# Streaming expert weights: the gate-and-up matrix in two pieces of 4 MB instead of four of 2 MB

### Which function is being tuned?

```python
def expert_block(args):
    xb, e = args                                   # rows of tokens sent to expert e
    gu = xb @ w_gu[e] + b_gu[e]                    # w_gu[e]: 1024 x 2048, 8 MB
    gate, up = gu[:, :D_EXPERT], gu[:, D_EXPERT:]
    gate = jnp.minimum(gate, SWIGLU_LIMIT)
    up = jnp.clip(up, -SWIGLU_LIMIT, SWIGLU_LIMIT)
    hid = (up + 1.0) * (gate * jax.nn.sigmoid(SWIGLU_ALPHA * gate))
    return hid @ w_down[e] + b_down[e]             # w_down[e]: 1024 x 1024, 4 MB
```

### What does the change do?

The gate-and-up matrix comes as two pieces (0 and 1) of 4 MB, each with four k-steps, in which a partition's data is one run of 32 KB in HBM (before: 16 KB). The down matrix stays as two pieces of 2 MB, now 2 and 3. Only piece 0 has two slots (4 MB in `ring`, 4 MB in `heads`). TensorE waits for a load, and gives a slot back, once per four k-steps in place of two. The waits ahead of the first fills are regrouped: the load of the former piece 3, which waited for nothing, is now part of piece 1.

```diff
-NPIECE = 6
-AHEAD = 2
+NPIECE = 4
+AHEAD = 1
 PIECE = 2 * SLOT
...
         def piece(s):
-            flat_ = ringf if s < NPIECE else heads
-            o = (s if s < NPIECE else s - NPIECE) * PIECE
-            return flat_[:, o:o + PIECE]
+            flat_, o, n = ((ringf, 0, 2), (ringf, 2, 2), (ringf, 4, 1), (ringf, 5, 1), (heads, 0, 2))[s]
+            return flat_[:, o * PIECE:(o + n) * PIECE]
...
                 if not (isinstance(ii, int) and (p == 0 or k < AHEAD)):
                     sp.wait_ge(piece_used[s], piece_done(k, p, ii))
-                if k < 4:
-                    src = gu_rows[bass.ds(e, 1), k // 2, :, (k % 2) * PIECE:(k % 2 + 1) * PIECE]
-                else:
-                    src = down_rows[bass.ds(e, 1), k - 4]
+                src = gu_rows[bass.ds(e, 1), k] if k < 2 else down_rows[bass.ds(e, 1), k - 2]
                 sp.dma_start(piece(s), one(src)).then_inc(piece_loaded[s], 16)
...
-            for k, released in ((3, ()), (0, (mix_used[0][0], mix_used[0][2])), (1, (mix_used[1][0], mix_used[1][2])),
-                                (2, (mix_used[0][1], mix_used[1][1])), (4, (out_used[0], out_used[1])),
-                                (5, (out_used[2], out_used[3]))):
+            for k, released in ((0, (mix_used[0][0], mix_used[0][2], mix_used[1][0], mix_used[1][2])),
+                                (1, (mix_used[0][1], mix_used[1][1])), (2, (out_used[0], out_used[1])),
+                                (3, (out_used[2], out_used[3]))):
                 for s_ in released:
-                    sp.wait_ge(s_, 1 if k >= 4 else KT // 2)
+                    sp.wait_ge(s_, 1 if k >= 2 else KT // 2)
                 fill_piece(k, 0, 0)
...
                 for k in (0, BIAS, *range(1, KT)):
-                    s = piece_slot(k // 2, p)
-                    if k != BIAS and k % 2 == 0:
-                        pe.wait_ge(piece_loaded[s], 16 * piece_fills(k // 2, p, ii) + 16)
+                    s = piece_slot(k // 4, p)
+                    if k != BIAS and k % 4 == 0:
+                        pe.wait_ge(piece_loaded[s], 16 * piece_fills(k // 4, p, ii) + 16)
...
-                    if k != BIAS and k % 2:
+                    if k != BIAS and k % 4 == 3:
                         ins.then_inc(piece_used[s], 1)
...
                 for f in range(FT):
-                    s = 4 + f // 4
+                    s = 2 + f // 4
...
-                dve.wait_ge(piece_used[3], 2 + it)
+                dve.wait_ge(piece_used[1], 2 + it)
```

More of the change, by code:

```diff
@@ L971, in turn @@
                             else:
-                                c0 += (k % 2) * SLOT
+                                c0 += (k % 4) * SLOT
                                 lhsT, rhs = xT[:, k % 4, k // 4, :], piece(s)[:, c0:c0 + 512]
```

### What did one profiled run look like?

The page is one execution under the profiler, slowest core; times in us unless marked ns, Lnnn a source line. Parts: engine busy times, 40 slices in busy tenths (PEclk is TensorE's granted clock), DMA queues, the critical chain, the costliest instruction groups (busy, mean ns, idle before and its releaser), DMA issues.

```text
span 1504.7 us, 17388 instructions
## 1 busy us (share of the span) xinstructions
PE 1405.9 (93%) x6798; PEld 736.7 (49%) x6798; DVE 430.2 (29%) x1051; ACT 218.2 (15%) x477; POOL 34.1 (2%) x35
## 2 busy tenths in 40 slices
PE   7999799999799989999999999999999999999997
PEld 6888688888688642333333333333333233332332
DVE  4577544443000132131131131122113112211312
ACT  1443222221000000011011011011101101110111
POOL 0000001100000000000000000000000000000000
PEclk9999899999899979999999999999999999999999
DMA  7460422421645537999999999999999999999993
GB/s 268 148 224 33 178 98 77 145 74 71 253 167 232 230 133 300 425 429 428 429 427 430 427 430 427 430 427 429 428 429 427 429 428 429 428 428 429 428 429 135
DMA packets 58047, 474.63 MB, mean 315 GB/s; under 512 B 17968, under 2 KB 22464, under 8 KB 28192
## 3 DMA queue, kind: packets, MB, share of 16 engines
q1 hardware_dynamic: 57008, 472.37, 75.8%
q10 hardware_dynamic: 1008, 1.84, 0.4%
HBM read 471.55 MB, written 2.64 MB: 315 GB/s over the span
## 4 chain that ended last, share of the span: by engine, by line
PE 55%; DMA 38%; DVE 4%; ACT 1%; issue 1%; SPq 0%; POOLq 0%; POOL 0%; DVEq 0%; ACTq 0%
DMA ring<-moe_gu 37%; PE PS L974 16%; PE PS L587 12%; PE PS L996 5%; PE PS L728 3%; PE PS L693 3%; PE PS L683 2%; PE PS L880 2%; PE PS L911 1%; PE PS L706 1%; PE PS L948 1%; PE PS L780 1%; DMA ring<-w_gates 1%; PE PS L917 1%; PE PS L642 1%
## 5 line engine op out<-in xcount | busy, mean ns | idle before, releaser
L974 PE MATMUL PS<-ring,cqk 128*64 128x512 f32 x1536 | 346.0, 598 | 40.9 <-DMA ring<-moe_gu 25.3
L974 PEld LDWEIGHTS PS<-ring,cqk 128*64 128x64 f32 x1536 | 105.1, 137 | 278.2 <-issue 220.6
L996 PE MATMUL PS<-ring,cv 128*64 128x512 f32 x1024 | 226.8, 595 | 0.0
L1784 DVE TENSOR_SCALAR og<-PS 128x512 f32<-128x512 f32 x32 | 22.1, 691 | 699.3 <-PE PS L974 699.3
L587 PE MATMUL PS<-xnT,ring 128*128 128x256 f32 x896 | 211.7, 389 | 8.3 <-DMA ring<-w_gates 8.3
L587 PEld LDWEIGHTS PS<-xnT,ring 128*128 128x128 f32 x896 | 170.2, 195 | 31.7 <-DMA ring<-w_gates 8.7
L996 PEld LDWEIGHTS PS<-ring,cv 128*64 128x64 f32 x1024 | 70.7, 137 | 135.1 <-issue 127.9
L974 PE MATMUL PS<-heads,cqk 128*64 128x512 f32 x512 | 116.9, 598 | 11.1 <-ACT og L1241 11.1
L1231 ACT ACTIVATE thv<-og 128x512 f32<-128x512 f32 x32 | 20.2, 630 | 549.8 <-DVE og L1784 549.8
L1772 DVE TENSOR_TENSOR h<-h,PS 128x512 f32<-128x512 f32 x132 | 81.8, 682 | 8.1 <-PE PS L948 8.1
L974 PEld LDWEIGHTS PS<-heads,cqk 128*64 128x64 f32 x512 | 33.9, 136 | 93.1 <-issue 67.8
(11 more groups left out here) (245 smaller groups left out, 1104.3 us busy)
## 6 DMA issues: line engine op xcount, KB each, us to landing
ring<-moe_gu SPq DMA_DIRECT2D x96, 2048.0 KB, 23.9
ring<-moe_down SPq DMA_DIRECT2D x64, 2048.0 KB, 21.7
heads<-moe_gu SPq DMA_DIRECT2D x32, 2048.0 KB, 22.5
ring<-w_gdn SPq DMA_DIRECT2D x20, 1024.0 KB, 6.7
ring<-w_rg SPq DMA_DIRECT2D x8, 1024.0 KB, 10.2
ring<-w_gates SPq DMA_DIRECT2D x8, 1024.0 KB, 4.9
ring<-w_bg SPq DMA_DIRECT2D x8, 1024.0 KB, 5.2
ring<-w_gdn SPq DMA_DIRECT2D x8, 512.0 KB, 4.5
```

Source lines behind the costliest of these rows:

```text
L974: ins = mm(PS[half * CAP:(half + 1) * CAP, bank_, :], lhsT, rhs, start=(k == 0), stop=(k == KT - 1))
L996: ins = mm(PS[half * CAP:(half + 1) * CAP, DN, :], hidT[:, f % 4, f // 4, :], piece(s)[:, (f % 4) * D + half * 512:(f % 4) * D + (half + 1 ...
L1784: v.tensor_scalar(eg_, bank(0), LIMIT, None, ALU.min).then_inc(*S.ends("g", it))
```

### What were the times without the change?

| | before |
|---|---|
| median of 3 runs | 1506.55 us |
| the profiled execution's own time | 1506.57 us |
| span of its trace | 1504.7 us |
| TensorE matmul busy (PE) | 1405.9 us, 93% |
| VectorE busy (DVE) | 430.2 us, 29% |
| HBM read | 471.55 MB |
| chain of waits: PE / DMA | 55% / 38% |
| of it, loads of the gate-and-up matrix | 37% |

### What happened to the run time?

The edit hardly moved the run time (+0.16%).

Over 20 runs each, the kernel after takes 1510.57 us (1506.56 to 1511.35) and the kernel before 1507.92 us (1503.77 to 1508.99). The ratio is 1.0016, with a 95% interval of 1.0009 to 1.0023: slower by 2.4 us, clear of the noise, and less than 0.2% (the interval reaches 0.23%). Single runs of one kernel fall into groups some 2 us apart, which go with the mean granted clock (0.979, 0.980 or 0.981 to 0.982), so a median of five or six runs can be off by 1 to 2 us and the differences between stretches of the traces are the finer measure.

The account below looks back on a forecast made before the run. The prediction took the weight stream to bound the expert loop, with TensorE close behind. From 1506.6 us it added 3.6 us at the start and 3.6 at the end, took off 2.5 for the rate: 1511 us, range 1504 to 1516.

Parts of the forecast that it names:

- What bounds the loop: In the expert loop: the weight stream sets the pace, 29.4 us per expert at 429 GB/s, with TensorE close behind.
- TensorE's own turn: In the expert loop: TensorE's work for one expert takes about 28.1 us when it need not wait for weights.
- The edge at the start: At the loop's first load: the first gate-and-up slot is released one quarter matrix later, delaying everything streamed afterwards, +3.6 us.
- The edge at the end: At the last expert waiting for data: 7.2 us of matmuls follow its final gate-and-up landing instead of 3.6, +3.6 us.
- A continuous stream between the edges: Inside the loop: the single 4 MB slot frees about 7 us after landing, its refill due 19.6 us after; no cost.
- The rate: In the weight stream: 32 KB runs halve the packets of two thirds of the bytes, saving 0.3% of 900 us, 2.5 us.
- The sum and the chances: Whole kernel: 1511 us, with chances of 0.15 for faster, 0.28 for within 0.2%, 0.57 for slower.
- The other side: In the loop: about 100 ns fixed cost per packet, so the stream outruns TensorE, about 1485 us; faster got 0.15.

### Why was the prediction right in its sum and where a term was off?

The main cause of the outcome: the coarser pieces cost 7.1 us at the two ends of the weight stream, and the longer runs gave back 4.5 us of it. With the 4 MB pieces and 16 KB runs the kernel took 1515.48 us against 1507.14 us before (ratio 1.0048); with 32 KB runs in the same slots it is 1510.57 us against 1507.92 us (ratio 1.0016).

**What bounds the loop.** The prediction said that the weight stream sets the pace and TensorE follows closely. In the trace after, the DMA share is 1.00 to 1.01 in the loop, and TensorE still waits about 1 us ahead of the last gate-and-up landing of a turn (1.02 us at 1449.70 us). The traces bear this out, and so does the kernel before with its first load of the loop held back by 3.6 us and nothing else moved: it took 3.3 us more at the end, which would not be so if TensorE had bounded the loop. The forecast of 28.1 us for TensorE's own turn holds as well: in the trace before, expert 30's turn lasts from 1436.36 to 1465.64 us, 29.3 us with 1.15 us of waiting for data in it.

**The edge at the start.** Forecast: +3.6 us, because the first slot is given back a quarter matrix later. The first load of the loop came 10.6 us after expert 0's first matmul in place of 7.2 us: +3.4 us. That delay put alone into the kernel before gave +3.3 us (1510.40 against 1507.14 us). This step held.

**The edge at the end.** Forecast: +3.6 us, because twice the matmuls stand behind the last landing that is waited for. The time from there to the end went from 55.5 to 59.2 us: +3.7 us. With nothing changed in the kernel before but that TensorE waits for the third and the fourth quarter of the matrix together, the same stretch became 59.0 us, and the time rose by a ratio of 1.0033 (1.0020 to 1.0046). This step held too.

**A continuous stream between the edges.** Forecast: the second half matrix, which has only one slot of 4 MB, gets it back in time for its refill; and that its first load, ahead of the loop, can no longer start partly early does no harm. With 4 MB slots and 16 KB runs the stretch from the loop's first load to the last wait for data was 874.9 us, against 875.0 us before; and ahead of the loop's first load the queues stood still from 560 us on, more than 8 us before the first matmul that uses these weights. This held.

**The rate.** This is the term that was mis-sized. The prediction took 2.5 us off, 0.3% of 900 us. It had no row that priced the length of a run, though it took one for that: the stretch from 500 to 540 us, read as one of shorter runs at 366 GB/s per full share. Nearly all of its bytes moved in runs of 16 KB, the length that the loop has. These are the queues' rows of the kernel before for that stretch (packets, MB, share of 16 engines):

```profile
q1 hardware_dynamic: 481, 7.09, 46.9%
q10 hardware_dynamic: 192, 0.66, 5.5%
```

The 7.09 MB moved in packets of 16 KB, and only the 0.66 MB in packets of 4 KB. Half of these 16 KB packets took 611 ns or less, no more than in the loop; the first ones of a load that meets an idle queue took up to 1959 ns, and they lower the rate. So the 2.5 us had no measured ground, and that their size came within a factor of two is luck.

Measured: 4.5 us off the stretch between the edges (875.0 to 870.5 us), and 344.50 MB in place of 342.60 in the same 800 us, 0.55%. With the queue always full (600 to 1400 us) a 32 KB packet took 1217.0 ns and two of 16 KB 2 x 614.7 ns, so a packet that is saved is worth 12.4 ns (13 ns over the whole execution). The 7680 large packets of the stretch between the edges, over 16 engines, give 480 x 12.4 = 6.0 us. Packets also overlap slightly less (a share of 100.4% in place of 100.6%, some 1.8 us of 875), which leaves about 4 us, near the 4.5 us measured. This account of where the gain arises is only worked out, not shown by a run; that it belongs to the longer runs is shown. With one load of 4 MB per half matrix but runs of 16 KB the stretch was again 875.0 us, so the gain is that of the runs and not of fewer loads.

The Trainium skill, page "DMA: Bandwidth & Descriptors", section "Where 436 GB/s comes from", puts the ceiling of the ports at 435.2 GB/s. The traces agree as far as they go: 342.60 MB in 800 us are 428 GB/s and 344.50 MB are 431 GB/s, below that ceiling (single slices of 20 us of the trace after read up to 442 GB/s). By the page's number, no length of run could have brought more than about 1.6%; this last figure is an estimate from that number.

**The sum and the chances.** Against the 1506.6 us of the kernel before that it started from, the prediction saw +4.7 us before rounding; with the rate sized as measured it would have been 3.6 + 3.6 - 4.5 = +2.7 us, and +2.4 us was measured. That the predicted 1511 us lies so near the measured 1510.57 us is in part luck: the kernel before came out at 1507.92 us over 20 runs, 1.3 us above the start of the sum, and this made up for most of the rate term's miss. The largest chance, 0.57, was given to slower by over 0.2%; the measured 0.16% lies inside the band that got 0.28. The larger gain in rate moved it there.

**The other side.** The rival forecast was a fixed cost of 100 ns per packet, got from the same stretch of 500 to 540 us, which would have ended near 1485 us. It is refuted: the cost is 12 to 13 ns. The lower rate of that stretch came from its first packets behind an idle queue and, for a small part, from the packets of 4 KB.

### What carries over to other kernels?

In this loop, which a stream bounds, the grain of the pieces cost nothing in the middle and its full price at the two ends: the first release after the buffers are full, and the work behind the last landing that is waited for. Price both from the trace by the work that one piece feeds, here 3.5 us each for a quarter matrix, and the rate by megabytes per stretch with full queues, not by the share in a half-empty one. A finer first and last piece with long runs between them would be the next thing to weigh; it was not tried here.

### What did the runs show of the hardware that was not expected?

Loads over 64 of the 128 partitions ran at half rate. With each half matrix fetched by two such loads and the runs still 32 KB, the stream fell from 431 to about 210 GB/s while they ran, with the engines still shown 91% busy, a 32 KB packet took 2499 ns in place of 1221 ns, and the kernel 2336.47 us in place of 1510.57 us. The first load covered partitions 0 to 63 and the second 64 to 127, one behind the other in the same queue.

The Trainium skill, page "SBUF — State Buffer", section "Door 1: The DMA port swizzle", says that partitions 0 to 63 reach only eight of the sixteen ports, and 64 to 127 the other eight. The halved rate and the doubled packet time agree with that; which port a packet used is in no trace here.

At the other end, the count of loads had no cost that can be measured: 192 loads of 2 MB or 128 loads in all (64 of 4 MB and 64 of 2 MB), both with 16 KB runs, gave the same 874.9 and 875.0 us between the edges.
